# 144 dense and 112 gathered tokens in two expert layers, in place of 152 and 104

## The diff under test

Eight tokens leave the dense part for the gathered part. The third gathered group now has 16 tokens with 8 pairs a tile in 16 tiles, in place of 8 tokens with 16 pairs a tile in 8 tiles; the other two groups stay. There are 112 tiles a layer in place of 104, and 36 groups of gates in place of 38. The later gathers are paced at 1.04 steps a tile in place of 1.22, and the turn of the third group's rows comes 8 steps earlier. The arena places behind the activations stay where they were.

```diff
-DT_TOK = 152
-GT0, GT1, GT2 = 192, 160, 152
+DT_TOK = 144
+GT0, GT1, GT2 = 192, 160, 144
...
-TILES0, TILES1, TILES2 = 64, 32, 8
+TILES0, TILES1, TILES2 = 64, 32, 16
+GATHER_AT = 19456
+MOVES = 2 + 2 + 4 + P // TILES2
...
-LATE_ROWS_AT = 48
+LATE_ROWS_AT = 40
...
-    return LAST_GATHER_AT - (TILES - 1 - j) * 122 // 100
+    return LAST_GATHER_AT - (TILES - 1 - j) * 104 // 100
...
-                    if MOVE_AT < j <= MOVE_AT + 16:
+                    if MOVE_AT < j <= MOVE_AT + P // TILES2:
                         h = j - MOVE_AT - 1
-                        pool.dma_start(picked[8 * h:8 * h + 8, :, TILES0 + TILES1:TILES],
+                        pool.dma_start(picked[TILES2 * h:TILES2 * h + TILES2, :, TILES0 + TILES1:TILES],
                                        pack[GT2 - P:GT1 - P, :, h * TILES2:(h + 1) * TILES2]).then_inc(pack_moved, 16)
                     if j == TILES0 // 2:
-                        pool.wait_ge(pack_moved, 16 * (24 * l + 24))
+                        pool.wait_ge(pack_moved, 16 * (MOVES * l + MOVES))
```

More of the change, by code:

```diff
@@ L179, in program @@
         fold = sb("fold_parts", [P, 64 + 32 + 32])
-        pick8 = sb("pick_eight", [P, P])
+        pick = sb("pick_rows", [P, P])
         pack = sb("choice_pack", [P, 2, P])
@@ L256, in program @@
         early_scores = at4(16, NKEYS)
-        assert at4.at <= NKEYS * DT_TOK
-        at4 = Places(NKEYS * DT_TOK)
+        assert at4.at <= GATHER_AT
+        at4 = Places(GATHER_AT)
         PAIR = at4(GBUF, 2 * D)
@@ L261, in program @@
         REPEATED = ACC[:, 0:2, :].rearrange("p n (k t) -> p n k t", k=KD)
-        at4 = Places(NKEYS * DT_TOK)
+        at4 = Places(GATHER_AT)
         SCORES = {(0, 0): early_scores[:, 0:8, :], (0, 4): early_scores[:, 8:16, :], (1, 0): at4(8, NKEYS),
                   (1, 4): ACC[:, 2, :].rearrange("p (h n) -> p h n", n=NKEYS)}
-        at4 = Places(NKEYS * DT_TOK + 2 * 2 * D)
+        at4 = Places(GATHER_AT + 2 * 2 * D)
         QT = at4(PH, T)
@@ L691, in _ @@
             for _ in range(16):
-                mm(bank[5][:, 0:P], pick8[:], pick8[:], start=True, stop=True)
+                mm(bank[5][:, 0:P], pick[:], pick[:], start=True, stop=True)
             pe.wait_ge(first_loaded, 16)
@@ L1027, in peer @@
                         for q in range(2):
-                            last = mm(bank[2 + q][:], pick8[0:TILES2, :], GX[0:TILES2, 0, q * 512:(q + 1) * 512], start=True, stop=True)
+                            last = mm(bank[2 + q][:], pick[0:TILES2, :], GX[0:TILES2, 0, q * 512:(q + 1) * 512], start=True, stop=True)
                         last.then_inc(S["pair_rows"], 1)
@@ L1307, in _ @@
                 move(0)
-                pool.wait_ge(pack_moved, 16 * (24 * l + 2))
+                pool.wait_ge(pack_moved, 16 * (MOVES * l + 2))
                 j = GBUF + sum(ROUTE_TILES) + 3
@@ L1743, in _ @@
             V.memset(stat[:, 253:254], 1.0).then_inc(one_ready, 1)
-            V.memset(pick8[:], 0.0).then_inc(one_ready, 1)
+            V.memset(pick[:], 0.0).then_inc(one_ready, 1)
             def hybrid(l):
@@ L1770, in hybrid @@
                     V.memset(fold[:, 96:128], 0.0).then_inc(bounds_done, 1)
-                    V.tensor_copy(pick8[:].rearrange("p (a b) -> p a b", b=8), ident[:, 0:8].unsqueeze(1).broadcast_to([P, 16, 8])).then_inc(
+                    V.tensor_copy(pick[:].rearrange("p (a b) -> p a b", b=TILES2), ident[:, 0:TILES2].unsqueeze(1).broadcast_to([P, P // TILES2, TILES2])).then_inc(
                         bounds_done, 1)
                     dve.wait_ge(bounds_done, 10)
-                    V.tensor_reduce(fold[:, 120:128], ident[:].rearrange("p (a b) -> p b a", b=8), AX.X, ALU.add).then_inc(bounds_done, 1)
+                    V.tensor_reduce(fold[:, 128 - TILES2:128], ident[:].rearrange("p (a b) -> p b a", b=TILES2), AX.X, ALU.add).then_inc(bounds_done, 1)
                     dve.wait_ge(bounds_done, 11)
```

## What the kernel has to compute

```python
def peer_ffn(x, w_query, sub_keys, down, up):       # T = 256 tokens, D = 1024
    H, K, TB = PEER_HEADS, PEER_TOPK, PEER_TOKEN_BLOCK   # 8, 16, 128
    q = (xt @ w_query).reshape(T, H, 2, PEER_HALF)
    s = jnp.einsum('thcd,cnd->thcn', q, sub_keys).astype(jnp.float32)
    sv, si = lax.top_k(s, K)
    ...
    top_s, pos = lax.top_k(cand_s, K)
    idx = jnp.take_along_axis(cand_i, pos, axis=-1)
    gate = jax.nn.softmax(top_s, axis=-1)

    def expert_block(args):
        xb, ib, gb = args
        a = jnp.einsum('thkd,td->thk', down[ib], xb).astype(jnp.float32)
        c = (gb * jax.nn.gelu(a)).astype(up.dtype)
        return jnp.einsum('thk,thkd->td', c, up[ib]).astype(x.dtype)
```

## Where the time went without the edit

| | |
|---|---|
| time before, median of 3 | 2377.78 us (2370.82 to 2380.6) |
| profiled execution | 2374.57 us, span 2372.7 us |
| granted TensorE clock | 0.995 |
| TensorE busy | 97% of the span |
| VectorE busy | 58% |
| HBM read | 638.69 MB, 270 GB/s over the span |
| chain that ended last | TensorE 85%, DMA 11%, VectorE 2% |

### Its profile

One profiled execution on the slowest core, in us unless ns is written; L12 is line 12 of the kernel. 1 busy time (PEld: TensorE's weight loads), 2 busy tenths in 40 slices (PEclk: granted clock), 3 DMA queues, 4 the chain that ended last, 5 costly groups with the idle time before them and its releaser, 6 DMA issues.

```text
span 2372.7 us, 36494 instructions
## 1 busy us (share of the span) xinstructions
PE 2304.7 (97%) x14626; PEld 1949.5 (82%) x14626; DVE 1377.7 (58%) x2948; ACT 548.0 (23%) x1769; POOL 334.0 (14%) x390
## 2 busy tenths in 40 slices
PE   8999999999999999999999989999999999999998
PEld 7558999998999884599999989989866668776665
DVE  5845898994444478468889844444663332464334
ACT  2121225541101122322255301011310001451001
POOL 0000124441111200011244311111000000000000
PEclk9999999999999999999999999999999999999999
DMA  6313899999999942159999999999435433304341
GB/s 237 107 71 142 342 380 419 417 411 422 421 415 421 422 166 106 36 194 364 389 418 417 412 421 421 412 421 376 174 147 208 164 120 122 128 36 168 152 177 54
DMA packets 88326, 642.34 MB, mean 271 GB/s; under 512 B 11947, under 2 KB 14546, under 8 KB 15710
## 3 DMA queue, kind: packets, MB, share of 16 engines
q1 hardware_dynamic: 55676, 420.85, 44.8%
q0 software_dynamic: 31488, 218.34, 22.4%
q10 hardware_dynamic: 994, 0.82, 0.1%
HBM read 638.69 MB, written 1.06 MB: 270 GB/s over the span
## 4 chain that ended last, share of the span: by engine, by line
PE 85%; DMA 11%; DVE 2%; ACT 1%; issue 1%; SPq 0%; DVEq 0%; PEldq 0%
PE bank L960 22%; PE bank L982 14%; DMA weight_ring<-in_experts 11%; PE bank L644 8%; PE bank L678 8%; PE bank L601 5%; PE bank L566 4%; PE bank L971 3%; PE bank L615 2%; PE bank L879 2%; PE bank L631 2%; PE bank L520 2%; PE bank L1172 1%; PE bank L590 1%; PE bank L660 1%; PE bank L1216 1%
## 5 line engine op out<-in xcount | busy, mean ns | idle before, releaser
L982 PE MATMUL bank<-arena,weight_ring 128*128 128x152 f32 x4096 | 546.1, 294 | 31.8 <-DMA weight_ring<-in_experts 31.8
L982 PEld LDWEIGHTS bank<-arena,weight_ring 128*128 128x128 f32 x4096 | 531.8, 190 | 48.0 <-DMA weight_ring<-in_experts 28.1
L960 PE MATMUL bank<-hidden_T,weight_ring 128*128 128x152 f32 x4096 | 544.5, 293 | 0.0
L960 PEld LDWEIGHTS bank<-hidden_T,weight_ring 128*128 128x128 f32 x4096 | 533.1, 190 | 0.9
L2021 DVE CUSTOM_DVE_ANT_0 arena<-arena 128x1024 f32<-128x1024 f32 x208 | 258.3, 1242 | 335.6 <-DMA arena<-in_expert_rows,choice_by_pair 334.8
L1297 POOL DMA_INDIRECT arena<-in_expert_rows,choice_by_pair x208 | 216.8, 1043 | 832.6 <-DVE arena L2034 502.2
L2034 DVE SCALAR_TENSOR_TENSOR arena<-arena,pair_weights 128x1024 f32<-128x1024 f32 x202 | 260.2, 1288 | 14.5 <-ACT pair_weights L1494 14.0
L1492 ACT ACTIVATE pair_weights<-pair_dots 128x1 f32<-128x1 f32 x208 | 41.7, 200 | 526.8 <-DVE pair_dots L2021 526.7
L678 PE MATMUL bank<-arena 128*128 128x512 f32 x352 | 161.5, 592 | 0.0
L2242 DVE TENSOR_TENSOR arena<-arena 128x256 f32<-128x256 f32 x64 | 27.2, 425 | 226.4 <-ACT arena L1560 226.4
L601 PE MATMUL bank<-hidden_T,weight_ring 128*128 128x256 f32 (+1 forms) x576 | 131.6, 386 | 3.3 <-DMA weight_ring<-in_dense_h 3.0
(11 more groups left out here) (377 smaller groups left out, 2714.8 us busy)
## 6 DMA issues: line engine op xcount, KB each, us to landing
weight_ring<-in_experts SPq DMA_DIRECT2D x256, 1024.0 KB, 10.3
weight_ring<-in_dense_h SPq DMA_DIRECT2D x22, 2048.0 KB, 8.3
weight_ring<-in_mlp SPq DMA_DIRECT2D x32, 1024.0 KB, 6.8
arena<-in_mlp SPq DMA_DIRECT2D x32, 1024.0 KB, 6.8
weight_ring<-in_dense_nsa SPq DMA_DIRECT2D x9, 2048.0 KB, 7.8
weight_ring<-in_dense_rg SPq DMA_DIRECT2D x7, 2048.0 KB, 7.7
arena<-in_expert_rows,choice_by_pair POOLq DMA_INDIRECT x208, 11.2
arena<-distance_bias_scratch SPq DMA_DIRECT2D x2, 768.0 KB, 5.5
```

The costliest lines, as they stand in the source:

```text
L960: last = mm(bank[s % 3][:, 0:DT_TOK], w[:, k * P:(k + 1) * P], HT[:, k, 0:DT_TOK], start=k == 0, stop=k == KD - 1)
L982: last = mm(bank[4 + k // 2][:, (k % 2) * DT_TOK:(k % 2 + 1) * DT_TOK], w[:, k * P:(k + 1) * P], HACT[:, s, :], start=s == 0 and k % 2 == ...
```

## Timing with the edit

The kernel now needs 1.5% more time.

| | before | after |
|---|---|---|
| median | 2377.55 us (2370.82 to 2380.6) | 2412.52 us (2409.54 to 2414.31) |
| ratio | | 1.015 (95% interval 1.0125 to 1.0174) |
| profiled execution | 2374.57 us, span 2372.7 us | 2414.31 us, span 2412.5 us |
| TensorE busy | 97% | 94% |
| HBM read | 638.69 MB | 655.47 MB |

The change costs 35 us. HBM reads grow by 16.78 MB, which at 421 GB/s is 39.9 us.

The account below looks back on a forecast made before the run. Expert layers were taken as bound first by TensorE, then by DMA. Added bytes of 20 us less a 3.5 us lead gave 16.5 us per layer, 33 for two, taken as 30: 2408 us, range 2391 to 2421.

Parts of the forecast that it names:

- The bytes of the eight added tiles: Expert layers, from 400 us to the back stage's end: 8 gathered 1 MiB tiles, 8.4 MB at 421 GB/s, cost 20 us per layer.
- The saved columns: Expert products, both stages: 8 columns fewer save 12 us per stage and layer; in the back stage this only lengthens waits.
- The view that TensorE's time counts in full: Expert layers: weight waits come from load issue, gathers fit between, 26 us per layer saved, 2326 us; chance of faster 0.08.
- the pieces of 15 us in the chain: Back stage: the chain was said to run through waits of about 15 us for expert weights.
- The lead before DMA fills up: Hidden stage before about 400 us: earlier loads use idle bandwidth, 1.5 MB at 253 GB/s or 3.5 us per layer.
- 3 us of lead: At 346 us: of TensorE's 5.5 us lead about 3 us survive, as VectorE ends the routing at about 343 us.
- the sum without the reserve: Both expert layers: 20 - 3.5 = 16.5 us net cost per layer, 33 us for two.
- the reserve of 3 us: Total over two layers: 30 us taken in place of 33, as some waits may close.

## Review

### Why the prediction was right

**The bytes of the eight added tiles are the main cause.** Each expert layer has a hidden stage (TensorE's products with the down table) and a back stage (with the up table), while gathers run beside both. The forecast was that 8 more gathered tiles of 1 MiB a layer cost 20 us a layer, since DMA was already full, at 413 to 421 GB/s, from about 400 us to the end of the first back stage. HBM reads grew by 16.78 MB, 39.9 us at 421 GB/s. With the products at either width, the added tiles cost 36.9 us (2377.5 to 2414.35 us at 152 columns) and 39.7 us (2372.76 to 2412.5 us at 144; the kernel with 104 tiles leaves out half of the third group's pairs). With every one of the 112 gathers kept and only their bytes brought back to the old 638.69 MB, by 4 KB rows in 16 tiles a layer, the kernel took 2378.79 us, 33.7 us under the changed one. The Trainium skill, DMA: Bandwidth & Descriptors, section Specifications, puts the ceiling of the DMA fabric at 435 GB/s; the trace agrees in that no stretch of 30 us or more shows over 424. The same table gives about 358 GB/s as the limit of HBM for one core; the 421 GB/s measured here, on one core, are above it, and the measurement decides.

**The saved columns became waits, as forecast.** TensorE's 8 columns were put at 12 us in each of two stages of each layer, 48 us in all, and counted as lost but for a short lead. By busy time the products got 27.2 us shorter in the hidden stages (544.5 to 517.3 us), 13.6 a layer, and 13.6 us in the back stages (546.1 to 532.5 us), where each of the many waits adds to the busy time of the products behind it. The waits for weights grew by 60 us. Put back to 152 columns beside 112 tiles, the kernel took 2414.35 us, 1.8 us more than with 144. The view that TensorE's time counts in full, which would have given 2326 us, fell: 144 columns with 104 tiles took 2372.76 us. One reading behind the forecast was wrong without harm: the pieces of 15 us in the chain were called waits, but they are the transfers' own time; in the first back stage before the change TensorE waited for weights 28 times, 15.3 us in all and never more than 1.1. A second kind of wait was not forecast: late in the first hidden stage TensorE waits 5.4 us for the gates, whose one-hot matrices VectorE makes between tiles that come late. Of the 12 us of columns and 2 us of gates a layer, the first hidden stage ended only 6.3 us earlier.

**The lead before DMA fills up was worth what was forecast, and in the first layer partly by luck.** Until DMA is full, a faster TensorE frees weight buffers sooner, so that more is loaded. The forecast put this at 1.5 MB, 3.5 us a layer. From 222 to 400 us, before and after:

```profile
222.00:400.00 178.00, 178.00 (x1403) 176.55 (x1402) 154.20 (x496) 58.14 (x193) 42.70 (x56) 1.00 0.90 356
222.00:400.00 178.00, 176.55 (x1452) 174.32 (x1451) 156.16 (x498) 61.17 (x207) 37.34 (x51) 1.00 0.90 363
```

7 GB/s more over 178 us are 1.2 MB, 3.0 us at 421 GB/s; the same stretch of the second layer gives as much (357 and 364 GB/s over 179 us). Both layers' 6 us fit the 5.5 us that 144 columns gained with 104 tiles (0.7 to 9.0 us within its interval); the 1.8 us beside 112 tiles are less, within the spread of the runs. The way to the figure was only half right. TensorE was to keep 3 us of lead at the point where it transposes the routing's choices, because VectorE ends the routing 3 us before that point. From its first hidden product to that point TensorE took 123.4 us before in both layers, and 119.6 and 118.4 us after: 3.8 and 5.0 us gained. In the first layer VectorE did not hold it back. The routing itself ended 1.8 us earlier, 1.1 us before TensorE's transposes (start us, us):

```profile
340.87 0.29 DVE L2135 TENSOR_TENSOR arena<-arena,statistics 128x128 f32<-128x128 f32 x1
342.24 1.27 PE L522 MATMUL bank<-identity,arena 128*128 128x128 f32 x6
```

What took most of the rest of the lead were three waits for weights between 267 and 278 us, 1.45 us together, which the forecast did not have. Only in the second layer did TensorE wait for the routing, 1.1 us.

**The sum.** Forecast were 16.5 us a layer, 33 us in all, of which 30 were taken, on the ground that some waits may close. Measured were 35 us by the medians; in the profiled executions the first layer lost 17.5 us and the second 15.7. So the sum without the reserve was the better forecast; the reserve of 3 us had no cause in the trace. Up to 6.0 us may come from the eight more gathers, VectorE's work on them and the pace together, which the forecast left out: it is the difference between the run with the bytes alone taken back and the run with 104 tiles at 144 columns. Which of the three it is, or whether it is only where in time the bytes were taken back, stays open.

### What to carry to other kernels

Where two ways of doing the same work share a full DMA, weigh them by bytes: here eight tokens moved off TensorE took 41 us off its busy time and nothing off the weight traffic, and the rows they gathered came on top. A stage in which TensorE is 94% busy can still be bound by DMA; look at the rate beside the busy share, and ask which of the two a change relieves. An experiment that takes bytes away should keep every transfer's partitions and every buffer in use, or it measures a new wait.

### What the runs showed of the hardware

Gathers to 64 partitions with rows of 8 KB slowed the whole DMA: with them the rate in a full stretch fell from 421 to 262 GB/s at an unchanged busy share of 1.01, and weight loads to all 128 partitions beside them took 19 to 20 us in place of 15.6. Such a gather landed in 11.8 us, one of 128 rows in 12.2. The kernel with half the bytes in those gathers took 2441.45 us, 29 us more than the one with whole gathers. The Trainium skill, SBUF — State Buffer, section Door 1: The DMA port swizzle, says that partitions 0 to 63 reach only 8 of the 16 ports; a lower rate agrees with that, and that the loads beside it suffer is what the run adds. Rows of 4 KB to 128 partitions showed no such loss: in the run that had them in 16 tiles a layer a stretch of its back stage moved 420 GB/s.

```profile
590.00:650.00 60.00, 53.80 (x416) 50.90 (x415) 30.77 (x39) 7.43 (x28) 11.34 (x13) 1.00 1.01 420
```

The busy share of DMA did not tell these cases apart; the rate did.
